# Moving the dense dot blocks three periods later and the per-unit gelu behind them in a PEER layer's gather pipeline

## The chip, the cores and the metric

The kernel runs on one core of one Trainium2 chip. The metric is the device time of one execution in microseconds. DVE is the vector engine, ACT the scalar engine, POOL the GpSimd engine, PE the tensor engine, and SP the queue that issues plain transfers.

## What is computed

One decoder layer on 256 tokens of width 2048: an input projection, a sparse attention branch and a Mamba-2 branch, a merge, and then a PEER expert layer. The change touches the PEER layer alone:

```
s1, i1 = top_k(sc[..., 0, :], 16);  s2, i2 = top_k(sc[..., 1, :], 16)     # 8 heads
cand_s = s1[..., :, None] + s2[..., None, :];  cand_i = i1 * 128 + i2
top_s, pos = top_k(cand_s, 16);  eid = take(cand_i, pos);  gate = softmax(top_s)
u = peer_u[eid]                                   # 16384 x 2048, float32
act = gelu(einsum('bthkd,btd->bthk', u, h))
out = einsum('bthk,bthkd->btd', gate * act, peer_v[eid])
```

Each token picks 16 experts in each of 8 heads. For every pick a row of `peer_u` is dotted with the token, the gelu of it is multiplied with the gate, and this weighs a row of `peer_v`.

## The kernel before

**Units, gathers, periods.** The PEER work is cut into 16 units (2 token tiles of 128 x 8 heads), and a unit has 16 picks. For pick n of 256, POOL issues an indirect transfer of 128 rows of `peer_u` into one of 4 `u_slots` (1.05 MB if all rows are fetched), and one of `peer_v` into one of 8 `v_slots`. Both come from one POOL queue in a fixed order: in the steady part the u gathers up to n+19 are issued ahead of v gather n, so the order is u(n+19), v(n), u(n+20), v(n+1) and so on. `gather_u` waits until the dot four picks earlier has freed its slot (`u_free`), `gather_v` until PE has used the slot 8 picks earlier (`v_free`). An issue that waits holds all issues behind it.

**DVE** runs the dots in order (`some_dots`, line 1751). In unit u it runs 4 dots, then `weights_of(u-1)` (lines 1770 and 1775), which waits for the gelu of unit u-1, and then the other 12 dots, with the search for later units' experts between them (`top_experts`, units 1 to 7). Some dots have work after them (`after_dot`): the gates and one-hot tiles of the dense part.

**PE** runs 64 periods, 4 for each unit. In period p = 4u+q it multiplies the 4 v slots of that quarter (line 2434, needs the weights of unit u), and then does `beside(p)`.

**The dense part.** Experts with ids of the last 24 blocks of 128 (`FIRST_DENSE` = 13312 of 16384) are not gathered: their rows are skipped by the bounds check, and the 24 blocks are loaded whole by SP, 1.05 MB each. In a dense dot block PE turns one `peer_u` block (transposes, line 1983), ACT copies the four turned parts to `u_t` (line 1240), PE multiplies (line 2347) and ACT takes the gelu of the product (line 1242). SP loads block i when PE has turned block i-2; blocks 0 and 1 are loaded ahead of the first period. After the last block SP loads `x1_back` (2.1 MB). From period 28 to 35, PE sums gates per token and block (`dense_gates`, line 2383) from one-hot tiles that ACT (`hot_of`, lines 1265 and 1269) and DVE (`last_hot_of`) make, and DVE multiplies them in (`weigh_dense`). From period 36 the 24 `peer_v` blocks are loaded and multiplied (line 2395).

**ACT's order** in a period: the copies and the gelu of the dense block, then `hots`, then at q = 1 a softmax of later gates. In a period with q = 3 the unit's gelu, `unit_gelu(u+1)`, stands ahead of the dense block of that period: 16 small copies (line 1212), a wait for all dots of unit u+1, and 16 small gelus (line 1219).

**Constants**: dense dot block b runs in period b + `U_AT`, so in periods 1 to 24. The turned picks (`turn_picks`, `copy_picks`) come in period `PICKS_AT` = 27. `gates_of(0)` follows dot `GATE_DOT` = 132. Below, L is the moment at which the last v slot of a unit's last quarter lands, and a boundary is where DVE reaches `weights_of`.

Of the kernel before, what the change touches and what calls it, by code (L numbers as in the profile page):

```python
# [22 lines left out]
DENSE = 24  # L23
# [3 lines left out]
HOT_RING = 4  # L27
# [39 lines left out]
def hybrid_block(nc, x, g_norm1, w_in, g_cq, g_ckv, w_uq, w_ukv, g_qn, g_kn, w_iq, w_o_attn,  # L67
# [63 lines left out]
    top = [(nc.sbuf_base + 63) // 64 * 64]  # L131
    most = [0]

    def sb(name, shape, dtype=F32):
        size = 4
        for s in shape[1:]:
            size *= s
        t = nc.alloc_sbuf_tensor_at(name, shape, dtype, offset=top[0])
        top[0] += (size + 31) // 32 * 32
        most[0] = max(most[0], top[0])  # L140
        return t
# [107 lines left out]
    UNITS = NT * PH  # L249
    top[0] = r_after_y  # L250
    x1 = sb("x1", [P, NT, D])
    r_keys = top[0]
# [63 lines left out]
    r_keys_t = top[0]  # L316
    u_t = sb("u_t", [P, 2, TURN * P])
    dot_junk = sb("dot_junk", [P, D], BF16)
    top[0] = r_keys
    hot_gate = sb("hot_gate", [P, 2, CHUNK, DENSE])  # L320
    top[0] = r_late
    pick_hl = sb("pick_hl", [P, 2, UNITS * PK], U32)
# [24 lines left out]
    with ExitStack() as ctx:  # L347
        def sem(name):
            return ctx.enter_context(nc.semaphore(name))
# [94 lines left out]
        ut_full = sem("ut_full")  # L444
        ut_copied = sem("ut_copied")
        ut_used = sem("ut_used")
# [3 lines left out]
        picks_back = sem("picks_back")  # L450
# [49 lines left out]
        def top_units(u):  # L500

            return range(2 * u, 2 * u + 2) if u < 8 else range(0)
# [31 lines left out]
        U_TURNS = D // (TURN * P)  # L534
        CHUNKS = T // CHUNK
        HOTS = CHUNK // HOT
        U_AT, PICKS_AT, CHUNKS_AT, DENSE_V_AT = 1, 27, 28, 36
        MERGE_DOT, GATE_DOT, WEIGH_DOT, LAST_MERGE_DOT = 149, 132, 135, 244
        CHUNKS_EACH = 2
        assert CHUNKS_EACH * HOTS == HOT_RING  # L540

        def dense_u(period):

            return period - U_AT if 0 <= period - U_AT < DENSE else None
# [342 lines left out]
        def _(act):  # L887
# [313 lines left out]
            def spread_blocks():  # L1201
                for g in range(4):
                    for i in range(4):
                        yield slice(i * GROUP, (i + 1) * GROUP), slice(g * GROUP, (g + 1) * GROUP), g, slice(4 * i, 4 * i + 4)

            def spread_gates(u):

                act.wait_ge(scaled, u + 1)
                if u >= 2:
                    act.wait_ge(weighed, u - 1)  # L1210
                for lanes, tokens, g, picks in spread_blocks():
                    act.activation(gm_s[lanes, u % 2, :, g], gate_m[tokens, u, picks], ACT.Copy)

            def unit_gelu(u):
                if u:
                    spread_gates(u)
                act.wait_ge(u_free, PK * (u + 1))
                for lanes, tokens, g, picks in spread_blocks():
                    ins = act.activation(gelu_s[lanes, u % 2, :, g], dots[tokens, u % 2, picks], ACT.Gelu)  # L1219
                ins.then_inc(gelued, 1)  # L1220

            def selected(u):

                for v in top_units(u):
                    unit_softmax(v)
# [22 lines left out]
            def copy_picks():  # L1248

                act.wait_ge(picks_turned, 1)  # L1250
                act.activation(pick_t[:, 0:4, :].rearrange("p c t -> p (c t)"), small[:, 0, :],
                               ACT.Copy).then_inc(picks_back, 1)
                act.activation(pick_t[:, 4:6, :].rearrange("p c t -> p (c t)"), small[:, 1, 0:T],
                               ACT.Copy).then_inc(picks_back, 1)
# [36 lines left out]
            act.wait_ge(spilled, 16 * NT)  # L1291
            for u in range(UNITS):
                for q in range(4):
                    if q == 3 and u + 1 < UNITS:
                        unit_gelu(u + 1)
                    if 4 * u + q == PICKS_AT:
                        copy_picks()
                    dense_blocks(4 * u + q)
                    hots(4 * u + q)
                    if q == 1:  # L1300
                        selected(u + 1)

        @block.vector
        def _(dve):
# [14 lines left out]
            def step(instruction):  # L1319
                steps.mark(instruction)  # L1320
                steps.wait()
# [486 lines left out]
            def gates_of(k):  # L1808

                now = slice(CHUNK * k % P, CHUNK * k % P + CHUNK)  # L1810
                t = CHUNK * k // P
                hg = hot_gate[:, k % 2, :, :]
                if k == 0:
                    dve.wait_ge(picks_back, 2)
                if k >= 2:
                    dve.wait_ge(hot_used, HOTS * (k - 1))
                step(dve.tensor_tensor(hg, pick_t[:, t, now].unsqueeze(2).broadcast_to([P, CHUNK, DENSE]),
                                       iota_k[:, 0:DENSE].unsqueeze(1).broadcast_to([P, CHUNK, DENSE]), ALU.is_equal))
                dve.tensor_tensor(hg, hg, pick_t[:, 4 + t, now].unsqueeze(2).broadcast_to([P, CHUNK, DENSE]),
                                  ALU.mult).then_inc(hot_gated, 1)  # L1820

            def last_hot_of(j):

                t, first = HOT * j // P, HOT * j % P
                if j < HOT_RING:
                    dve.wait_ge(ut_full, U_TURNS * DENSE)
                if j >= HOT_RING:
                    dve.wait_ge(hot_used, j - HOT_RING + 1)
                dve.tensor_tensor(hot[:, j % HOT_RING, :, :],
                                  pick_t[:, 2 + t, first:first + HOT].unsqueeze(2).broadcast_to([P, HOT, NK]),  # L1830
                                  iota_n[:, :].unsqueeze(1).broadcast_to([P, HOT, NK]),
                                  ALU.is_equal).then_inc(hot_made, 1)
# [116 lines left out]
        def _(pe):  # L1949
# [375 lines left out]
            def dense_dots(b):  # L2325

                def turn_u(c):
                    n = U_TURNS * b + c
                    if n >= 2:
                        pe.wait_ge(ut_copied, n - 1)  # L2330
                    for i in range(TURN):
                        first = (TURN * c + i) * P
                        ins = transpose_to(small[:, n % 2, i * P:(i + 1) * P], dense_raw[:, b % 2, first:first + P])
                    ins.then_inc(ut_full, 1)

                pe.wait_ge(dense_landed[b % 2], (b // 2 + 1) * 16)
                turn_u(0)
                for c in range(U_TURNS):
                    n = U_TURNS * b + c
                    if c + 1 < U_TURNS:  # L2340
                        turn_u(c + 1)
                    pe.wait_ge(ut_copied, n + 1)
                    if c == 0 and b >= 2:
                        pe.wait_ge(d_taken, b - 1)
                    for i in range(TURN):
                        kc = TURN * c + i
                        ins = pe.matmul(pair_d[:, 0, b % 2 * T:(b % 2 + 1) * T], u_t[:, n % 2, i * P:(i + 1) * P],  # L2347
                                        h2_t[:, kc, :], start=kc == 0, stop=kc == KC - 1)
                    ins.then_inc(ut_used, 1)

            def turn_picks():

                pe.wait_ge(picks_ready, 1)
                pe.wait_ge(scaled, UNITS)
                pe.wait_ge(ut_copied, U_TURNS * min(PICKS_AT - U_AT, DENSE))
                for c in range(2):
                    for t in range(NT):
                        at = (NT * c + t) * P
                        transpose_to(small[:, 0, at:at + P], pick_hlf[:, c, t * PICKS:(t + 1) * PICKS])
                for t in range(NT):  # L2360
                    ins = transpose_to(small[:, 1, t * P:(t + 1) * P],
                                       gate[:, t * PH:(t + 1) * PH, :].rearrange("p u k -> p (u k)"))
                ins.then_inc(picks_turned, 1)
# [36 lines left out]
            def beside(period):  # L2400

                if period == 0:
                    pe.wait_ge(h2_ready, NT)
                    for r in range(KC // 2):
                        turn_h2(r)
                    pe.wait_ge(h2_copied, KC // 2)
                if period == PICKS_AT:
                    turn_picks()
                    pe.wait_ge(picks_back, 2)
                if dense_u(period) is not None:  # L2410
                    dense_dots(dense_u(period))
                for c in range(CHUNKS_EACH * (period - CHUNKS_AT), CHUNKS_EACH * (period - CHUNKS_AT + 1)):
                    if 0 <= c < CHUNKS:
                        dense_gates(c)
                for i in dense_v(period):
                    dense_sums(i)
# [53 lines left out]
```

## Time and profile before

| | |
|---|---|
| median of 3 runs | 2566.66 us (2564.42 to 2571.09) |
| profiled execution | 2564.42 us, its span 2562.7 us |
| busy share of the span | PE 83%, DVE 66%, ACT 38%, POOL 34% |
| PEER gathers and dots | from about 1290 us to the end |
| indirect and other POOL transfers | 445.34 MB |
| chain that ended last | PE 50%, DMA 24%, DVE 9%, POOL 7% of the span |

The page's shares are those of the whole span; the part that the change touches begins at about 1365 us and there the mix is another one, so it has to be read from stretches of the trace.

### The profile page before, as it was taken

The page shows a single profiled execution, that of the slowest core. Times are in us where ns is not written, and L with a number is a line of the kernel's source. Part 1 is how long each engine was busy: PE and PEld are TensorE (multiplying, and loading weights), DVE is VectorE, ACT ScalarE, POOL GpSimd, SP SyncE. Part 2 cuts the span into 40 slices and gives each one's busy share as a digit, 9 for nine tenths or more (in the row PEclk, how much of TensorE's full clock was granted, in tenths as well). Part 3 has the DMA queues.
Part 4 walks back from the last instruction along what each step waited for, and adds up shares of the span by engine and source line. Part 5 has one row for each costly group of instructions (what it writes and reads, how often), then busy time and mean ns, then how long its engine had stood idle before and what let it go on. Part 6 is the DMA issues. An engine that isn't in the chain of part 4 may idle for free.

```text
span 2562.7 us, 34647 instructions
## 1 busy us (share of the span) xinstructions
PE 2125.6 (83%) x11839; PEld 1581.7 (62%) x11839; DVE 1689.1 (66%) x2780; ACT 973.6 (38%) x1860; POOL 873.9 (34%) x632
## 2 busy tenths in 40 slices
PE   7999999999999999999995666677746877675756
PEld 6899888888888888878993444444524532221211
DVE  5888647766767766775687777667777754444452
ACT  4465545545545545545443222122327611110010
POOL 1400011000000000130025665556667655554574
PEclk9999999999999999999997888888976778897978
DMA  5444556665665665646689999999999999999998
GB/s 179 132 153 143 162 179 186 195 190 165 195 189 168 199 188 164 197 155 238 212 307 393 375 409 392 401 384 372 398 386 389 384 401 406 407 406 389 390 401 339
DMA packets 218940, 725.07 MB, mean 283 GB/s; under 512 B 32520, under 2 KB 67712, under 8 KB 157568
## 3 DMA queue, kind: packets, MB, share of 16 engines
q0 software_dynamic: 75584, 445.34, 44.0%
q1 hardware_dynamic: 142752, 278.14, 33.3%
q8 instruction: 59, 0.97, 0.1%
q14 instruction: 49, 0.40, 0.0%
q10 hardware_dynamic: 496, 0.23, 0.0%
HBM read 823.52 MB, written 4.26 MB: 323 GB/s over the span
## 4 chain that ended last, share of the span: by engine, by line
PE 50%; DMA 24%; DVE 9%; issue 8%; POOL 7%; ACT 1%; POOLq 0%; DVEq 0%; ACTq 0%
DMA u_slots<-in_peer_u_dram,eid 15%; DMA v_slots<-in_peer_v_dram,v_eid 9%; PE accA L1973 5%; PE accA L1975 4%; PE accA L1974 4%; PE accB L1973 4%; PE accB L1975 4%; PE accB L1974 4%; POOL v_slots L842 4%; POOL u_slots L818 3%; DVE dot_junk L1751 2%; PE accB L1967 2%; PE accB L1965 2%; PE accB L1966 2%; PE small L1983 2%
## 5 line engine op out<-in xcount | busy, mean ns | idle before, releaser
L1751 DVE CUSTOM_DVE_ANT_0 dot_junk<-u_slots,h 128x2048 bf16<-128x2048 f32 x240 | 549.9, 2291 | 360.9 <-DMA u_slots<-in_peer_u_dram,eid 341.9
L1312 DVE TENSOR_TENSOR w_lo<-w_raw,w_hi 128x1024 fp32r<-128x1024 f32 (+1 forms) x409 | 508.2, 1252 | 280.2 <-ACT w_hi L895 278.9
L895 ACT ACTIVATE w_hi<-w_raw 128x1024 fp32r<-128x1024 f32 (+1 forms) x420 | 442.1, 1057 | 404.4 <-PE accB L1975 121.5
L818 POOL DMA_INDIRECT u_slots<-in_peer_u_dram,eid x256 | 338.2, 1321 | 452.7 <-DVE dots L1751 308.3
L842 POOL DMA_INDIRECT v_slots<-in_peer_v_dram,v_eid x252 | 402.8, 1598 | 103.2 <-issue 88.2
L2434 PE MATMUL accA<-v_slots,weight 128*32 128x512 f32 x512 | 108.5, 994 | 207.8 <-DMA v_slots<-in_peer_v_dram,v_eid 192.2
L2434 PE MATMUL small<-v_slots,weight 128*32 128x512 f32 x496 | 102.7, 896 | 175.7 <-DMA v_slots<-in_peer_v_dram,v_eid 175.7
L1219 ACT ACTIVATE gelu_s<-dots 32x4 f32<-32x4 f32 x256 | 52.9, 207 | 457.0 <-DVE dots L1751 454.2
L2347 PE MATMUL pair_d<-h_t,u_t 128*128 128x256 f32 x768 | 180.1, 382 | 10.1 <-ACT u_t L1240 9.1
L2434 PEld LDWEIGHTS accA<-v_slots,weight 128*32 128x32 f32 x512 | 21.3, 153 | 257.3 <-issue 257.3
L787 POOL TENSOR_TENSOR y_skip<-x_tok,per_head_g 128x512 f32<-128x512 f32 x16 | 24.2, 1528 | 423.8 <-ACT x_tok L1123 423.8
L1240 ACT ACTIVATE u_t<-small 128x512 f32<-128x512 f32 x96 | 54.8, 596 | 295.4 <-PE small L1983 254.2
L2434 PEld LDWEIGHTS small<-v_slots,weight 128*32 128x32 f32 x496 | 20.5, 141 | 233.6 <-issue 233.6
L2347 PEld LDWEIGHTS pair_d<-h_t,u_t 128*128 128x128 f32 x768 | 140.2, 190 | 31.9 <-ACT u_t L1240 13.9
L1973 PE MATMUL accA<-w_hi,act_hi 128*128 128x512 f32 x352 | 142.0, 403 | 7.1 <-DVE w_lo L1312 3.6
L1965 PE MATMUL accB<-act_hi,w_hi 128*128 128x256 f32 x512 | 145.1, 283 | 1.7 <-ACT ya L1076 1.1
L1966 PE MATMUL accB<-act_lo,w_hi 128*128 128x256 f32 x512 | 144.8, 283 | 0.0
L1967 PE MATMUL accB<-act_hi,w_lo 128*128 128x256 f32 x512 | 144.8, 283 | 0.0
L1975 PE MATMUL accA<-w_hi,act_lo 128*128 128x512 f32 x352 | 138.8, 394 | 0.0
L1974 PE MATMUL accA<-w_lo,act_hi 128*128 128x512 f32 x352 | 138.7, 394 | 0.0
L1973 PE MATMUL accB<-w_hi,act_hi 128*128 128x512 f32 (+1 forms) x352 | 137.6, 391 | 0.0
L1975 PE MATMUL accB<-w_hi,act_lo 128*128 128x512 f32 (+1 forms) x352 | 135.7, 386 | 0.0
(444 smaller groups left out, 4760.6 us busy)
## 6 DMA issues: line engine op xcount, KB each, us to landing
w_raw<-in_w_in_dram SPq DMA_DIRECT2D x168, 512.0 KB, 3.6
w_raw<-in_w_in_dram SPq DMA_DIRECT2D x128, 256.0 KB, 2.9
w_raw<-in_w_o_ssm_dram SPq DMA_DIRECT2D x64, 512.0 KB, 4.8
dense_raw<-in_peer_u_dram SPq DMA_DIRECT2D x24, 1024.0 KB
dense_raw<-in_peer_v_dram SPq DMA_DIRECT2D x24, 1024.0 KB
w_raw<-in_w_o_attn_dram SPq DMA_DIRECT2D x32, 512.0 KB, 3.8
w_raw<-in_w_out_dram SPq DMA_DIRECT2D x32, 512.0 KB, 4.4
w_raw<-in_w_peer_q_dram SPq DMA_DIRECT2D x32, 512.0 KB, 5.9
```

Of the source, the lines that this page charges most:

```text
L818: pool.indirect_dma_start(u_slots[:, n % U_RING, :], None, peer_u[0], bass.IndirectOffsetOnAxis(ap=eid[:, u, k:k + 1], axis=0), bounds_che ...
L842: pool.indirect_dma_start(v_slot(n), None, peer_v[0], bass.IndirectOffsetOnAxis(ap=v_eid[:, u, m // 4, m % 4:m % 4 + 1], axis=0), bounds_c ...
L895: act.activation(w_hi[:, slot, :, 0:w], w_raw[:, slot, :, 0:w], ACT.Copy).then_inc(hi_split, 1)
L1312: dve.tensor_tensor(w_lo[:, slot, :, 0:w], w_raw[:, slot, :, 0:w], w_hi[:, slot, :, 0:w].bitcast(F32), ALU.subtract).then_inc(lo_split, 1)
L1751: dve.tensor_tensor_reduce(dot_junk[:, :] if i >= PK else slot, slot, h2[:, u // PH, :], 1.0, 0.0, ALU.mult, ALU.add, dots[:, u % 2, k:k + ...
L1965: pe.matmul(o, wh, ah, start=start and c % 2 == 0, stop=False, skip_group_check=True)
L1966: pe.matmul(o, wh, al, start=False, stop=False, skip_group_check=True)
L1973: pe.matmul(o, ah, wh, start=start, stop=False)
L1974: pe.matmul(o, ah, wl, start=False, stop=False)
L1975: ins = pe.matmul(o, al, wh, start=False, stop=stop)
L2347: ins = pe.matmul(pair_d[:, 0, b % 2 * T:(b % 2 + 1) * T], u_t[:, n % 2, i * P:(i + 1) * P], h2_t[:, kc, :], start=kc == 0, stop=kc == KC - 1)
L2434: ins = pe.matmul(ps[g * GROUP:(g + 1) * GROUP, c % 2, :], weight[:, u % 2, q, g, :], v_slot(n + g)[:, c * BANK:(c + 1) * BANK], start=h = ...
```

## The change

The first dense dot block moves from period 1 to period 4, so the last one moves from 24 to 27. `unit_gelu(u+1)` and `copy_picks` move behind the whole last period of a unit, its dense block and one-hot tiles included. In period 27, PE does the dense block ahead of `turn_picks`, and no longer waits there for ACT's copy. `turn_picks` now waits for all 96 copies. `hot_gate` moves from the storage of `h2` to that of `u_t`, for which `gates_of(0)` waits until the last product has used `u_t`; it comes one dot earlier (131). `last_hot_of` loses a wait that the new one implies.

```
-    top[0] = r_keys
+    top[0] = r_keys_t
     hot_gate = sb("hot_gate", [P, 2, CHUNK, DENSE])
...
-        U_AT, PICKS_AT, CHUNKS_AT, DENSE_V_AT = 1, 27, 28, 36
-        MERGE_DOT, GATE_DOT, WEIGH_DOT, LAST_MERGE_DOT = 149, 132, 135, 244
+        U_AT, PICKS_AT, CHUNKS_AT, DENSE_V_AT = 4, 27, 28, 36
+        MERGE_DOT, GATE_DOT, WEIGH_DOT, LAST_MERGE_DOT = 149, 131, 135, 244
...
                 for q in range(4):
-                    if q == 3 and u + 1 < UNITS:
-                        unit_gelu(u + 1)
-                    if 4 * u + q == PICKS_AT:
-                        copy_picks()
                     dense_blocks(4 * u + q)
                     hots(4 * u + q)
                     if q == 1:
                         selected(u + 1)
+                if u + 1 < UNITS:
+                    unit_gelu(u + 1)
+                if 4 * u + 3 == PICKS_AT:
+                    copy_picks()
...
                 if k == 0:
+                    dve.wait_ge(ut_used, U_TURNS * DENSE)
                     dve.wait_ge(picks_back, 2)
...
-                if j < HOT_RING:
-                    dve.wait_ge(ut_full, U_TURNS * DENSE)
...
-                pe.wait_ge(ut_copied, U_TURNS * min(PICKS_AT - U_AT, DENSE))
+                pe.wait_ge(ut_copied, U_TURNS * DENSE)
...
+                if dense_u(period) is not None:
+                    dense_dots(dense_u(period))
                 if period == PICKS_AT:
                     turn_picks()
-                    pe.wait_ge(picks_back, 2)
-                if dense_u(period) is not None:
-                    dense_dots(dense_u(period))
```

## Rows read from the trace of the kernel before

**Rows 1.** The page, part 2: DMA share and rate in 40 slices.

```profile
DMA  5444556665665665646689999999999999999998
GB/s 179 132 153 143 162 179 186 195 190 165 195 189 168 199 188 164 197 155 238 212 307 393 375 409 392 401 384 372 398 386 389 384 401 406 407 406 389 390 401 339
```

**Rows 2.** Windows of two units: PE, PEld, DVE, ACT, POOL busy; clock, DMA share, GB/s.

```profile
1607.90:1691.60 83.70, 59.04 (x320) 36.28 (x316) 57.49 (x133) 20.40 (x58) 42.91 (x33) 0.82 0.98 386
...
1847.00:1919.60 72.60, 36.76 (x219) 19.88 (x220) 59.21 (x139) 14.79 (x48) 47.96 (x32) 0.79 0.97 386
```

**Rows 3.** Waits of POOL, 1450 to 1920 us: total, times, longest.

```profile
POOL u_slots L818 <- DVE dots L1751: 117.9, 32, 7.0
```

**Rows 4.** Timeline of PE in period 11 (q = 3): start, duration, work, [idle before].

```profile
1603.09 3.62 PE L2434 MATMUL accA<-v_slots,weight 128*32 128x512 f32 x16 [5.73 <-DMA v_slots<-in_peer_v_dram,v_eid]
...
1608.36 1.09 PE L1983 MATMUL small<-ident,dense_raw 128*128 128x128 f32 x8
...
1614.13 3.62 PE L2347 MATMUL pair_d<-h_t,u_t 128*128 128x256 f32 x16
```

**Rows 5.** Timeline of ACT around the same period.

```profile
1597.67 3.46 ACT L1212 ACTIVATE gm_s<-gate_m 32x4 f32<-32x4 f32 x16
1601.14 3.48 ACT L1219 ACTIVATE gelu_s<-dots 32x4 f32<-32x4 f32 x16
...
1617.79 0.38 ACT L1242 ACTIVATE dense_head<-pair_d 128x256 f32<-128x256 f32 x1 [2.86 <-PE pair_d L2347]
```

**Rows 6.** Timeline of DVE: dot, the weights' first step, next dot.

```profile
1605.42 2.29 DVE L1751 CUSTOM_DVE_ANT_0 dot_junk<-u_slots,h 128x2048 bf16<-128x2048 f32 x1 [3.90 <-DMA u_slots<-in_peer_u_dram,eid]
...
1607.64 0.17 DVE L1770 TENSOR_TENSOR share_s<-gelu_s,gm_s 128x16 f32<-128x16 f32 x1
...
1612.23 2.28 DVE L1751 CUSTOM_DVE_ANT_0 dot_junk<-u_slots,h 128x2048 bf16<-128x2048 f32 x1
```

**Rows 7.** Timeline of POOL at that boundary.

```profile
1606.56 2.02 POOL L842 DMA_INDIRECT v_slots<-in_peer_v_dram,v_eid  x1 [0.30 <-issue]
...
1610.18 0.99 POOL L842 DMA_INDIRECT v_slots<-in_peer_v_dram,v_eid  x1 [0.30 <-issue]
```

**Rows 8.** Chain that ended last: u gathers issued at three boundaries (start, us).

```profile
1527.17 17.72 DMA u_slots<-in_peer_u_dram,eid
...
1608.88 17.81 DMA u_slots<-in_peer_u_dram,eid
...
1773.97 15.11 DMA u_slots<-in_peer_u_dram,eid
```

**Rows 9.** Timeline of PE: first product of periods 7, 19 and 27.

```profile
1521.33 3.54 PE L2434 MATMUL accA<-v_slots,weight 128*32 128x512 f32 x16 [6.14 <-DMA v_slots<-in_peer_v_dram,v_eid]
...
1767.45 3.36 PE L2434 MATMUL accA<-v_slots,weight 128*32 128x512 f32 x16 [6.12 <-DMA v_slots<-in_peer_v_dram,v_eid]
...
1914.28 3.33 PE L2434 MATMUL accA<-v_slots,weight 128*32 128x512 f32 x16 [12.38 <-DMA v_slots<-in_peer_v_dram,v_eid]
```

**Rows 10.** Windows where the queue ran thin, columns as in rows 2.

```profile
1420.00:1428.00 8.00, 0.00 (x0) 0.00 (x0) 6.63 (x6) 3.16 (x16) 6.71 (x3) 0.64 0.78 280
```

**Rows 11.** The same, after picks work on DVE.

```profile
1912.00:1916.00 4.00, 1.73 (x11) 0.50 (x15) 3.71 (x5) 0.00 (x0) 2.71 (x2) 0.50 0.52 213
1916.00:1920.00 4.00, 4.00 (x34) 1.44 (x26) 3.75 (x6) 0.00 (x0) 3.69 (x2) 0.85 0.97 289
```

**Rows 12.** Timeline of DVE before the thin stretch.

```profile
1898.96 2.29 DVE L1751 CUSTOM_DVE_ANT_0 dot_junk<-u_slots,h 128x2048 bf16<-128x2048 f32 x1
1909.82 2.29 DVE L1751 CUSTOM_DVE_ANT_0 dot_junk<-u_slots,h 128x2048 bf16<-128x2048 f32 x1 [0.25 <-DVE pick_hlf L1805]
```

**Rows 13.** Timeline of ACT in period 31, and of DVE at weights 8.

```profile
1973.50 3.48 ACT L1219 ACTIVATE gelu_s<-dots 32x4 f32<-32x4 f32 x16 [1.04 <-DVE dots L1751]
...
1986.52 1.15 ACT L1269 ACTIVATE hot<-hot,iota_k 128x1024 f32<-128x1024 f32 x1
1995.19 0.17 DVE L1770 TENSOR_TENSOR share_s<-gelu_s,gm_s 128x16 f32<-128x16 f32 x1
```

## The prediction

> **What bounds the kernel now.** I read the page's DMA line first [rows 1]. From the 21st slice on (about 1350 us) the DMA share is 9 tenths in every slice, at 372 to 409 GB/s, while in the slices before it is 4 to 8 tenths. The reader should see that the PEER part is bound by its transfers: PE and DVE both have idle time there, and the bytes do not depend on the order of the work. The change moves no bytes in or out. So it can only gain what DMA time is idle now, and it loses whatever idle time it makes.
>
> Then windows by unit [rows 2]. A unit takes 72.6 to 83.7 us; DVE is busy for 57.5 to 59.2 us of it, so it has 13 to 26 us of idle time in each unit. The DMA share is 0.97 to 0.98 at 386 GB/s: some 2 us idle in a unit, and some more lost to thin flow.
>
> Then the waits of POOL [rows 3]: between 1450 and 1920 us it waits 117.9 us in 32 waits for dots to free a u slot. This is the link that matters. POOL issues u and v gathers alternately in one queue, 4 u slots deep. If DVE stands still, at most four pairs of gathers remain on their way. After them nothing is issued, v gathers neither, for they stand behind the waiting u gather. So the question for each part is how long DVE stands still and how long the issued gathers last.
>
> **Price of a gather.** A gather fetches 13312/16384 of its rows if the picks are spread evenly, 0.85 MB, which at the 405 GB/s of the full slices [rows 1] is an estimate of 2.1 us; a dense block of 1.05 MB takes 2.6 us.
>
> **Part 1: the unit's gelu behind the dense block.** Take period 11 as the pattern. Now, ACT makes the gate copies and gelus of the unit at 1597.67 to 1604.62, ahead of PE's product with the last v slots at 1603.09 [rows 4, 5]. All dots it needs are done by then. DVE ends its dot at 1607.7 and does the weights at 1607.64 without a wait [rows 6]: the gelu costs nothing today. Queued order explains why DVE is there: dot 16w+19, the last before `weights_of(w)`, uses the u gather issued right behind the last v gather of period 4w-1. So DVE comes to the weights 4.6 us after L (1607.7 less 1603.09).
>
> With the change ACT first serves the whole dense block of that period. PE needs 5.3 us for the v product (1603.09 to 1608.36) and 9.4 us to the end of the dense products (1617.75) [rows 4]; ACT's gelu of the block ends at 1618.17 [rows 5]. Only then come 3.46 + 3.48 us of small copies and gelus [rows 5], to 1625.1, or L + 22.0. DVE, which stands at L + 4.6, now waits 17.4 us. Queued behind it: the weights, the first part of the expert search, and all further dots; POOL waits for those dots, and PE for the weights of period 4w.
>
> How much of 17.4 us is covered? The u gather issued just after the last dot (1608.88) lands 17.81 us later, at 1626.7 [rows 8], and the v gather issued behind it (1610.18, [rows 7]) lasts 2.1 us more: the transfers run dry at 1628.8. They start again when the next dot has freed a slot. From the weights to the next dot's start are now 4.6 us (1607.64 to 1612.23 [rows 6]), the dot takes 2.45 us with its read-out, so it ends at 1632.2. A second dot follows at once, and this holds POOL: a POOL issue that starts during a dot ends some 0.87 us after the dot (1606.56 + 2.02 = 1608.58 against the dot's end at 1607.71), where one beside no dot takes 0.99 us [rows 6, 7]. So the first new gather gets off at 1632.2 + 2.45 + 0.87 = 1635.5: 6.7 us of idle transfers.
>
> The same working for the first of these boundaries: L = 1521.33 [rows 9], gelu at 1543.3, restart 10.4 us later at 1553.7, dry at 1527.17 + 17.72 + 2.1 = 1547.0 [rows 8]: 6.7 us. For the fourth: L = 1767.45, restart at 1799.9, dry at 1773.97 + 15.11 + 2.1 = 1791.2: 8.7 us. Five boundaries are of this kind (units 2 to 6, periods 7, 11, 15, 19, 23), at 7.3 us on average: **+36 us**. Bounds: if the restart needs no second dot and counts from the first dot's start, 1.8 us each (9 us); if nothing covers the stall, 17.4 us each (87 us). I take the value worked out, since both its ends are rows of this trace.
>
> The Trainium skill bears on the restart. "SBUF — State Buffer", section "Who interferes with whom", has it that GpSimd's descriptor writing is locked out by DVE's two-port modes, and that an instruction with two SBUF inputs collides only with GpSimd's reads; by that the dot would not hold POOL, and each restart would come 2.3 us sooner, 12 us less in the sum. The trace disagrees, with 2.02 against 0.99 us, so the sum goes by the rows.
>
> After the restart DVE runs dots back to back to catch up, and each of them lets only about one issue through. Such a stretch is in the trace: after picks work on DVE that delays a dot from 1901.25 to 1909.82 [rows 12] the transfers fall to 213 and 289 GB/s in two slices of 4 us [rows 11]. DVE lags 17.4 - 7 = 10 us behind and has 13 to 26 us of idle time in a unit, so it recovers within the unit. I take 1 us for each of five units, **+5 us** (0 to 15).
>
> Unit 7 (period 27) has more in its way: gelu at L + 22.0, then `copy_picks`, `gates_of(0)` and the weights, small operations for which I put 1 us each as an estimate, so 1914.28 [rows 9] + 25.0 = 1939.3; two dots and the hold (5.8 us) take it to 1945.1. Against that, the last issue comes at L + 5.8 = 1920.1 as in the pattern, lands 15.1 to 17.8 us later [rows 8], one v gather adds 2.1, and `x1_back` (2.1 MB, 5.2 us) is loaded just then: dry at 1942.5 to 1945.2. **+2 us** (0 to 8).
>
> Units 8 and 9 (periods 31, 35) only swap gelu and one-hot tiles on ACT. Now gelus and tiles end at 1987.7, and DVE wants the weights at 1995.19 [rows 13]; in the other order the gelus end at about the same 1987.7. Cover 7.5 us, cost nothing; without that cover the 7 us of gelus would fall on DVE. From unit 10 on ACT has nothing in between, and nothing changes.
>
> **Part 2: dense blocks three periods later.** Three block loads (3 x 2.6 = 7.8 us) leave the first three dense periods for a later, full stretch. In those periods unit 1's search, with one dot between its parts, makes DVE the pace: in 1420 to 1428 DVE is busy 6.63 of 8 us and the DMA share is 0.78 [rows 10]. Where DVE paces, a load taken away only leaves the transfers idle; where the gathers pace, it comes back. **+3 us** (0 to 7.8). At the other end the three blocks of periods 25 to 27 come near the thin stretch at 1912 to 1932, whose first two slices lose 3.1 us (213 and 289 GB/s against 410, 4 us each) [rows 11] and which I put at 5.9 us as a whole; DVE will itself be late there, so I count only **-3 us** (-5.9 to 0).
>
> **Part 3: the rest.** `gates_of(0)` one dot earlier, its wait on `ut_used`, and the dropped waits of `last_hot_of` and of PE in period 27 go together at nothing. `ut_used` is complete 8 us before the `picks_back` wait ends; PE's next work after period 27 waits for weights anyway. The ACT wait that the change removes for dense blocks (gelus ahead of them) is small: PE waits for a v landing after each dense block (5.73 us in [rows 4]), and this hides it. The changed place of `hot_gate` costs no instruction.
>
> **Sum.** 36 + 5 + 2 + 3 - 3 = +43 us on the profiled execution's 2564.4: 2607.4. That execution is 2.2 us below the median of the runs shown, so on the median's footing 2609.6; I give 2608, as DMA loss already present in a unit may be counted twice by a little.
>
> **The rivals.**
>
> *The issued gathers cover the stall.* If the queue after 1608.88 is deeper than I read it, or POOL restarts at once, the stall falls into DVE's idle time, 13 to 26 us in a unit. For it: DVE has 26 us idle in one of the units, 13 in the other [rows 2]. Against it: an idle DVE in the trace is idle because it waits for landings, and [rows 8] show landings that end before the stall does. Time: 2567 + 5 for the odd parts = 2567 to 2574. Chance 0.12, of it 0.10 within 0.3%.
>
> *Faster.* One mechanism, in periods 25 to 27: the three later blocks fill the thin stretch of 1912 to 1932 and take back its 5.9 us, while the gathers at the start run ahead by their 7.8 us. Time: 2566.7 - 7.8 = 2559 or, by the stretch alone, 2561. It decides only if the stall at the boundaries costs under some 1 us each, which [rows 5, 8] speak against. Chance 0.06.
>
> *DVE becomes the bound.* A unit then takes DVE's 57.5 us plus 17.4 us of stall plus its waits for landings, none of which is shared: all of 17.4 us at six boundaries, 104 us, 2671. For it: the thin stretch shows that a DVE delay of 8.6 us already costs 5.9 us [rows 11, 12]. Against it: for most units 57.5 + 17.4 = 75 us is less than 80. Half of it is possible: 2625 to 2650. Chance 0.12.
>
> *The change does not do what it says:* if the gelu ended before the dense block after all. ACT's order in the code leaves no way to that.
>
> **How the numbers follow.** My forecast (slower by 15 to 60 us) has 0.70, the rivals 0.12, 0.06 and 0.12. A measurement of this kernel tells about 0.3% (7.7 us) from no change. Slower: 0.70 + 0.12 + 0.02 = 0.84; the same 0.10; faster 0.06. The range leaves out the faster case and the lower half of the covered one, and the upper part of the last: 2575 to 2640.
>
> **What would show it.** At the weights (line 1770) of units 2 to 7 DVE waits some 17 us for the gelus of line 1219 over 90 us in all, where it waits for nothing there now [rows 6]. About 20 us after L the DMA share drops in a 4 us slice to under 0.5, once in each of these units, and the same for POOL's waits on dots. Units 2 to 6 are longer by 7 to 9 us each; units 9 to 15 are as long as before. If the wait is there but no DMA gap, the cover was misread. If the gap is 15 us, the restart was. If the stretch before period 7 grows by more than 8 us, part 2 was.

## The result and the profile after

The changed kernel takes 2640.9 us (median of 4 runs) against 2568.9 us (median of 4 runs) of the kernel before: a ratio of 1.027 (95% interval 1.023 to 1.031), 2.7% slower. One of its four executions was slow, at 5611.9 us, and stands in that median; the other three took 2630.9, 2638.8 and 2642.9 us, and the ratio is worked out from these. On the footing of the prediction, 2566.7 us, the ratio gives 2636 us, where 2608 was forecast: inside the range of 2575 to 2640 us, but near its upper end. DVE's wait at the weights and the direction came as forecast; the loss is 72 us by the medians, 70 us with the median of those three, 74.5 us by the spans of the two profiles (2637.2 less 2562.7), where the sum had 43 us.

First the page's DMA share and rate of the kernel after, the lines to set beside [rows 1].

```profile
DMA  5454556566566565566788978977989999999998
GB/s 183 123 164 128 177 182 197 163 190 199 167 191 194 164 199 191 165 223 208 265 343 333 403 309 329 406 316 304 388 330 354 363 401 414 401 406 397 385 404 337
```

From the 21st to the 32nd slice the rate is now 304 to 363 GB/s in nine of twelve slices; from the 33rd on it is as before. Then DVE at the first boundary (the start of the weights of unit 2, to set beside [rows 6]): start, duration, work, [idle before it and its releaser].

```profile
1523.83 2.29 DVE L1752 CUSTOM_DVE_ANT_0 dot_junk<-u_slots,h 128x2048 bf16<-128x2048 f32 x1 [3.00 <-DMA u_slots<-in_peer_u_dram,eid]
1544.29 0.18 DVE L1771 TENSOR_TENSOR share_s<-gelu_s,gm_s 128x16 f32<-128x16 f32 x1 [18.15 <-ACT gelu_s L1219]
...
1548.88 2.28 DVE L1752 CUSTOM_DVE_ANT_0 dot_junk<-u_slots,h 128x2048 bf16<-128x2048 f32 x1
1551.31 2.29 DVE L1752 CUSTOM_DVE_ANT_0 dot_junk<-u_slots,h 128x2048 bf16<-128x2048 f32 x1
```

The last v gather of period 7 is multiplied from 1521.45 on, so the gelus end at L + 22.8 us (22.0 were forecast), and DVE waits 18.15 us. The waits of units 2 to 6 are 18.15, 18.32, 17.65, 18.72 and 17.43 us, 90.3 us in all. What POOL does meanwhile (to set beside [rows 7]):

```profile
1527.00 0.99 POOL L818 DMA_INDIRECT u_slots<-in_peer_u_dram,eid  x1 [2.73 <-DVE dots L1752]
1528.56 0.99 POOL L842 DMA_INDIRECT v_slots<-in_peer_v_dram,v_eid  x1 [0.57 <-issue]
1552.04 2.43 POOL L818 DMA_INDIRECT u_slots<-in_peer_u_dram,eid  x1 [22.49 <-PE accB L2433]
1554.77 0.99 POOL L842 DMA_INDIRECT v_slots<-in_peer_v_dram,v_eid  x1 [0.30 <-issue]
```

POOL issues nothing for 22.5 us. The releaser named is PE, but this POOL issue waits for a dot's slot; the wait ends with the dot that started at 1548.88 and is done at 1551.2, 0.9 us before the issue's record starts. And the transfers, in windows of 4 us at that boundary (columns as in [rows 2]):

```profile
1536.00:1540.00 4.00, 0.98 (x5) 0.53 (x3) 0.00 (x0) 2.84 (x14) 0.00 (x0) 1.00 0.80 332
1540.00:1544.00 4.00, 0.00 (x0) 0.00 (x0) 0.00 (x0) 3.79 (x19) 0.00 (x0) 0.54 0.20 82
1544.00:1548.00 4.00, 2.69 (x16) 0.72 (x20) 3.33 (x19) 0.24 (x2) 0.00 (x0) 0.50 0.04 14
1548.00:1552.00 4.00, 4.00 (x29) 1.19 (x22) 3.86 (x10) 0.00 (x0) 0.00 (x0) 0.68 0.00 0
1552.00:1556.00 4.00, 3.75 (x23) 3.16 (x21) 3.85 (x15) 1.68 (x3) 3.42 (x2) 1.00 0.23 41
1556.00:1560.00 4.00, 4.00 (x22) 3.55 (x21) 3.85 (x3) 0.60 (x1) 3.63 (x2) 1.00 0.89 346
```

Taking the shares as full time, they run out at about 1541 and start again at about 1555: some 14 us idle, where the prediction had 6.7. The last two gathers before the gap, issued at 1527.00 (u) and 1528.56 (v), with their time from issue to landing at the end of the line, and the whole window from the last issue to the next one:

```profile
u_slots<-in_peer_u_dram,eid POOLq DMA_INDIRECT x1, 18.0
v_slots<-in_peer_v_dram,v_eid POOLq DMA_INDIRECT x1, 18.3
```

```profile
1528.56:1552.04 23.48, 14.90 (x79) 8.75 (x78) 7.22 (x28) 8.88 (x37) 0.99 (x2) 0.78 0.49 200
```

So they land at 1545.0 and 1546.9, although the engines are nearly idle from 1541 on. Two units of the kernel after, against [rows 2], from weights to weights:

```profile
1636.65:1729.70 93.05, 58.79 (x320) 36.17 (x320) 57.45 (x133) 20.40 (x58) 49.01 (x32) 0.79 0.85 343
...
2140.65:2593.80 453.15, 293.71 (x1145) 106.88 (x1144) 219.77 (x201) 37.68 (x183) 270.94 (x187) 0.82 1.00 403
```

The first is the unit that took 83.7 us before: 9.4 us longer, with DVE's busy time the same (57.45 against 57.49 us). The second reaches from unit 9's weights to those of the last unit. It took 452.8 us before: no change there. The loss is all in front of it.

### The profile page after: what moved, and what is told of

Read it like the earlier page. It is cut to its first block, busy times and chain, and to the rows that moved or that the text cites. A ratio compares the mean times of both kernels' runs of the same rounds, so it can differ in the third digit from the quotient of the medians.

```text
span 2637.2 us, 34646 instructions
## 1 busy us (share of the span) xinstructions
PE 2145.1 (81%) x11839; PEld 1590.6 (60%) x11839; DVE 1689.8 (64%) x2780; ACT 973.6 (37%) x1860; POOL 909.9 (35%) x632
## 2 busy tenths in 40 slices
DMA packets 218940, 725.07 MB, mean 275 GB/s; under 512 B 32520, under 2 KB 67712, under 8 KB 157568
## 4 chain that ended last, share of the span: by engine, by line
PE 52%; DMA 20%; POOL 9%; DVE 8%; issue 8%; ACT 2%; POOLq 0%; DVEq 0%; ACTq 0%
DMA v_slots<-in_peer_v_dram,v_eid 11%; DMA u_slots<-in_peer_u_dram,eid 9%; PE accA L1973 4%; PE accA L1975 4%; PE accA L1974 4%; POOL v_slots L842 4%; PE accB L1973 4%; PE accB L1975 4%; PE accB L1974 4%; POOL u_slots L818 4%; DVE dot_junk L1752 3%; PE accB L1967 2%; PE accB L1966 2%; PE accB L1965 2%; PE small L1983 2%
## 5 line engine op out<-in xcount | busy, mean ns | idle before, releaser
L818 POOL DMA_INDIRECT u_slots<-in_peer_u_dram,eid x256 | 389.2, 1520 | 493.3 <-DVE dots L1752 278.7
L842 POOL DMA_INDIRECT v_slots<-in_peer_v_dram,v_eid x252 | 388.1, 1540 | 101.0 <-issue 89.9
L2347 PEld LDWEIGHTS pair_d<-h_t,u_t 128*128 128x128 f32 x768 | 140.5, 190 | 27.6 <-ACT u_t L1240 11.7
```

Of the source, the lines that this page charges most:

```text
L818: pool.indirect_dma_start(u_slots[:, n % U_RING, :], None, peer_u[0], bass.IndirectOffsetOnAxis(ap=eid[:, u, k:k + 1], axis=0), bounds_che ...
L842: pool.indirect_dma_start(v_slot(n), None, peer_v[0], bass.IndirectOffsetOnAxis(ap=v_eid[:, u, m // 4, m % 4:m % 4 + 1], axis=0), bounds_c ...
```

## The experiments

**The gelu put back.** The changed kernel, with the gelu ahead of the last dense block again.

```
                 for q in range(4):
+                    if q == 3 and u + 1 < UNITS:
+                        unit_gelu(u + 1)
                     dense_blocks(4 * u + q)
...
-                if u + 1 < UNITS:
-                    unit_gelu(u + 1)
                 if 4 * u + 3 == PICKS_AT:
                     copy_picks()
```

> The changed kernel with the unit's gelu put back ahead of the last dense block of the unit; the later dense blocks, the later picks copy, the moved gate storage all stay. Theory A (the stall of DVE at the weights is the whole loss): 2567 to 2580 us, no wait of DVE at the weights in units 2 to 6. Rival B (the later dense blocks cost a good part, as their loads leave a stretch that DVE paces for a full one): 2590 us or more, with no wait at the weights either.

Measured: 2575.0 us against 2571.2 us, ratio 1.0021 (1.0011 to 1.0030). Rival B falls. The order of ACT carries nearly all of the loss; the later dense blocks and what goes with them carry 0.2% or 5.4 us, 9.3 us between the two profiles. Where these come from, its windows tell. First, from the weights of unit 6 to those of unit 7:

```profile
1847.30:1932.60 85.30, 68.17 (x390) 44.81 (x382) 59.87 (x141) 25.43 (x70) 52.51 (x37) 0.92 0.96 384
```

This takes 85.3 us against 72.6 us in [rows 2]; the weights of units 2 and 6 start at 1526.02 and 1847.00 us against 1525.93 and 1846.72 before. So the three blocks taken from the front bring nothing there, and cost where they are added. The front stretch, in the kernel before and in the kernel after:

```profile
1400.00:1440.00 40.00, 21.21 (x120) 11.29 (x120) 32.44 (x65) 11.23 (x44) 25.91 (x16) 0.74 0.93 349
```

```profile
1400.00:1440.00 40.00, 10.42 (x64) 2.65 (x64) 33.84 (x69) 9.76 (x38) 25.75 (x16) 0.65 0.82 292
```

The block loads are gone, POOL issues 16 gathers in both, and the share falls from 0.93 to 0.82. Where the loads arrive, from the weights of unit 6 to those of unit 8, in the kernel before and with the gelu put back:

```profile
1846.72:1995.19 148.47, 90.40 (x581) 57.02 (x581) 112.38 (x209) 67.02 (x198) 105.34 (x69) 0.75 0.98 388
```

```profile
1847.00:2005.03 158.03, 126.04 (x757) 84.99 (x749) 113.72 (x212) 76.20 (x214) 104.45 (x69) 0.80 0.97 384
```

POOL issues 69 gathers in both. The second window is 9.6 us longer and moves 3.1 MB more (384 x 158.03 less 388 x 148.47), which is the three loads; at 386 GB/s these take 8 us. The rest, some 1.5 us, goes with a share of 0.97 in place of 0.98.

**The gelu moved alone.** The kernel before, with that one step.

```
                 for q in range(4):
-                    if q == 3 and u + 1 < UNITS:
-                        unit_gelu(u + 1)
...
+                if u + 1 < UNITS:
+                    unit_gelu(u + 1)
```

> The kernel before with only the gelu moved behind the unit's last dense block; dense blocks stay in periods 1 to 24. Theory A: waits of 17 to 19 us at the weights of units 2 to 6, one of some 5 us in unit 1, none in unit 7, which has no dense block in period 27. At 10 to 12 us each for five, 2615 to 2630 us. Rival B: well under 2610 us.

Measured: 2632.0 us against 2571.2, ratio 1.0232 (1.0213 to 1.0252). The median lies 2 us above theory A's interval, and rival B falls again. DVE waits 17.9 to 18.9 us at the weights of units 2 to 6, as expected, but two other waits were not: 2.6 us in unit 1, where some 5 us were expected, and 10.6 us in unit 7, where none was. In unit 7 the gelus stand behind the copy of the picks, which comes only at 1987.5; they end at 1996.5. The parts of 2.3% and 0.2% make up the 2.7% within their intervals, though not exactly: the late gelu of unit 1 is in this kernel alone, as the change takes the dense block of period 3 away.

**The gate copies ahead, the gelus behind.**

```
-                if u:
-                    spread_gates(u)
                 act.wait_ge(u_free, PK * (u + 1))
...
+                    if q == 3 and u + 1 < UNITS:
+                        spread_gates(u + 1)
                     dense_blocks(4 * u + q)
```

> The changed kernel with the 16 small copies of the gates (3.5 us) put ahead of the last dense block, and only the 16 gelus behind it. Theory A, with a loss that grows as long as the stall: the gelus end 3.5 us sooner at six boundaries, 21 us less than the changed kernel, 2613 to 2622 us. Rival C (what costs is the restart behind the stall, the POOL issue held by dots, and not the length): less than 8 us gained, 2630 us or more.

Measured: 2618.3 us, ratio 1.0182 (1.0164 to 1.0199). In theory A's interval, with five boundaries that wait where six were expected. The wait at the first boundary:

```profile
1539.31 0.18 DVE L1771 TENSOR_TENSOR share_s<-gelu_s,gm_s 128x16 f32<-128x16 f32 x1 [14.27 <-ACT gelu_s L1217]
```

On average 4.2 us came off each of five stalls, 21 us, and the profiled span is 20 us shorter (2617.0 against 2637.2): of the last 4 us of the stall nothing is covered. Rival C falls.

**The gelu in the middle of the dense block.** This measures the cover itself.

```
                     act.activation(u_t[:, n % 2, :], small[:, n % 2, :], ACT.Copy).then_inc(ut_copied, 1)
+                    if c == 1 and after_two is not None:
+                        unit_gelu(after_two)
...
-                    dense_blocks(4 * u + q)
+                    dense_blocks(4 * u + q, u + 1 if q == 3 else None)
...
-                if u + 1 < UNITS:
+                if u + 1 < UNITS and dense_u(4 * u + 3) is None:
                     unit_gelu(u + 1)
```

> The changed kernel with the unit's gelu (its gate copies too) put between the second and the third copy of the unit's last dense block. The gelus then end near L + 14 us and DVE waits 9 to 10 us at the weights of six boundaries. It tells how much of a stall the issued gathers cover. If they cover 10.7 us, as the prediction's steps have it (17.4 less 6.7), nothing is lost: 2570 to 2580 us, as with the gelu put back. If they cover about 7 us, as the straight line through the changed kernel (18 us) and the one with early gate copies (14.5 us) says, 2 to 4 us are lost at each of six: 2586 to 2598 us.

Measured: 2597.8 us, ratio 1.0117 (1.0100 to 1.0133), against 1.0021 with no stall. DVE waits at five boundaries, none of them in unit 7. So a stall of this length does cost, and the cover of 10.7 us that the prediction's steps contain is refuted. This kernel also delays the third and fourth copy of the dense block by the 7 us of the gelus, which can be a part of its loss; the kernel with a lead of 17, below, has nearly the same stall without that. First the wait, then the windows:

```profile
1533.34 0.18 DVE L1773 TENSOR_TENSOR share_s<-gelu_s,gm_s 128x16 f32<-128x16 f32 x1 [10.08 <-ACT gelu_s L1219]
```

```profile
1532.00:1536.00 4.00, 2.02 (x5) 1.66 (x6) 2.27 (x11) 2.33 (x9) 0.00 (x0) 0.75 0.95 381
1536.00:1540.00 4.00, 3.62 (x17) 2.71 (x19) 4.00 (x16) 0.38 (x1) 0.00 (x0) 0.82 0.33 137
1540.00:1544.00 4.00, 4.00 (x38) 1.61 (x31) 3.71 (x12) 0.00 (x0) 2.60 (x2) 1.00 0.08 35
1544.00:1548.00 4.00, 3.75 (x21) 3.15 (x20) 3.85 (x8) 1.68 (x3) 3.49 (x2) 1.00 0.89 299
```

They run out at about 1537, 12 us after the last v issue at 1525.67, as in the changed kernel (about 1541, after 1528.56), though DVE ends its wait 11 us sooner. What is left of the gap is DVE's way from the weights to the first dot's end, and the issue.

**A shorter lead of u over v.** Two kernels, with the gelu left where the change has it. The lead decides when the dot ahead of the weights comes, counted from L.

```
-                ahead = ... n + min(LEAD + 1, PK - 3 + (n - V_RING) // 2)
+                ahead = ... n + min((PK if n < 12 * PK else LEAD + 1), PK - 3 + (n - V_RING) // 2)
```

The second has `PK + 2` in place of `PK`.

> The changed kernel with u gathers 15 instead of 19 picks ahead of the v gathers up to v gather 192, so that the dot ahead of the weights comes four pairs of gathers later against the unit's last v gather. Theory A: the gelus at L + 22 us are ready when DVE comes to the weights; its waits of 18 us fall to under 3 us and the time to 2570 to 2590 us. Rival D (the late weights cost through PE, which stands 8 us ahead of each first period of a unit, and through the v slots that it frees late): PE waits longer still, and the time stays above 2610 us.

> The changed kernel with u gathers 17 instead of 19 picks ahead up to v gather 192. The dot ahead of the weights then comes two pairs of gathers, some 9 to 10 us, later against L, so the stall falls from 18 to 8 or 9 us with the gelu left where the change has it. If the cover is some 6.5 us whatever shortens the stall: 2 to 3 us lost at each boundary, 2586 to 2600 us, near the kernel with the gelu in the middle of the dense block. If the gelu's place counts in itself (PE's late weights): above 2605 us.

Measured: 2582.2 us, ratio 1.0045 (1.0028 to 1.0061) with a lead of 15; 2583.0 us, ratio 1.0063 (1.0045 to 1.0080) with 17, 3 us under its interval. The waits of DVE at the weights between 1450 and 1950 us with a lead of 17, and PE's for the weights in the whole PEER part with 15:

```profile
DVE share_s L1771 <- ACT gelu_s L1219: 43.8, 5, 10.0
```

```profile
PE accA L2433 <- DVE weight L1776: 98.6, 8, 18.9
```

With 15 the gelus are as late as in the changed kernel, and PE waits for weights 98.6 us in all and up to 18.9 us at once (69.5 and 18.2 us in the changed kernel); still five sixths of the loss are gone. So late weights cost little through PE (rival D falls); they cost through DVE standing still. What a shorter lead is worth by itself, with the gelu in its old place, was not tried.

**One dot in the place of two behind the stall.**

```
-                    n = 1 if u == 1 else 2
+                    n = 1 if u == 1 or dotted[0] == 4 else 2
```

> The changed kernel with one dot instead of two between the first and the second part of the expert search, so that the first POOL issue behind the stall is not begun during a second dot. Units 2 to 7. If a dot holds POOL's issue, the transfers start again 2.3 us sooner at five boundaries: 8 to 12 us less than the changed kernel, 2624 to 2631 us. If the hold at the restart is of no weight, as the transfers are made up later or DVE's lag counts alone: within 4 us of the changed kernel.

Measured: 2634.4 us (2627.4 to 2639.2), ratio 1.0261 (1.0242 to 1.0280). The hold itself is there: POOL's first issue behind the stall now takes 0.99 us in place of 2.43.

```profile
1551.80 0.99 POOL L818 DMA_INDIRECT u_slots<-in_peer_u_dram,eid  x1 [21.91 <-DVE dots L1752]
1553.09 2.96 POOL L842 DMA_INDIRECT v_slots<-in_peer_v_dram,v_eid  x1 [0.30 <-issue]
```

But the v issue behind it now falls into a dot and takes 2.96 us. The profiled execution was 11.5 us shorter than the changed kernel's (2627.4 against 2638.9), the median is 4.4 us below the changed kernel's 2638.8, between the two expectations, and the ratios do not differ beyond their intervals. It stays open what the hold is worth.

**The kernel before, with its dots placed otherwise.** The kernel before, with one dot first in the search as above, and a dot between the two units' id copies on DVE.

```
-                    n = 1 if u == 1 else 2
+                    n = 1 if u == 1 or dotted[0] in (4, 15) else 2
...
                     for u in units:
+                        if u != units[0]:
+                            between()
                         for lanes, ids in spread(u):
```

> The kernel before with one dot instead of two at the first place of the search, and with a dot between the two units' id copies (6.2 us at a stretch on DVE), so that no stretch of DVE keeps a slot from POOL for so long. If the thin flow after those copies (2 to 4 us in a unit) comes from the stretch, 5 to 15 us less than before: 2553 to 2566 us. If it only moves, no change within 4 us.

Measured: 2566.3 us against 2569.1, ratio 0.9984 (0.9976 to 0.9993). Shorter by 2.8 us at the medians. The interval of the ratio leaves out 1, but the gain is under 0.2%, and less than the 5 us expected at least: it lies within the 4 us that were expected if the thin flow only moves.

## Why the prediction was right or wrong

The forecast was 15 to 60 us slower. The measured 69 us (2636 less 2567) are more; they lie inside the range only because it took in the upper part of a rival's band (2625 to 2650 us), and that rival's mechanism did not happen. That much is luck.

The loss against the stall, all from the profiles. The time between the weights of units 2 and 6 covers four unit lengths; it is 320.8 us before (1525.93 to 1846.72).

| kernel | mean wait at units 2 to 6, us | between weights 2 and 6, us | lost for each unit, us |
|---|---|---|---|
| gelu put back | 0 | 321.0 | 0.0 |
| lead 15 | under 1 | 323.0 | 0.6 |
| lead 17 | 8.8 | 328.2 | 1.8 |
| gelu in the middle | 9.2 | 332.2 | 2.8 |
| gate copies ahead | 13.9 | 348.5 | 6.9 |
| one dot first | 16.1 | 354.7 | 8.5 |
| the change | 18.1 | 366.3 | 11.4 |
| gelu moved alone | 18.3 | 365.9 | 11.3 |

From 9 us on, a microsecond of stall costs about one: the line through the last five rows reaches nothing lost at 6 to 7 us. This is the cover, and what the rest of the unit makes up for is in it.

- *The transfers are the bound and the bytes fixed.* Held: 725.07 MB in both pages, and the time follows the idle DMA.
- *The gelus end at L + 22.0, and DVE waits 17.4 us.* Held: L + 22.8 at the first boundary, and 18.1 us on average. The rival in which the change would not do what it says is out.
- *The issued gathers last until 17.8 + 2.1 us after the last issues.* **This step failed.** As landings the two numbers held: at the first boundary the last gathers landed at 1545.0 and 1546.9, where 1544.9 and 1547.0 were worked out. What failed is the reading of the last landing as the moment at which the transfers run dry. With nothing issued behind, the share is 0.80 in 1536 to 1540, 0.20 in 1540 to 1544 and 0.04 in 1544 to 1548: the share is a mean over 16 DMA engines, so for the last 6 us before the landing only a few of them still had work. The bytes tell it better: from the last v issue on 4.7 MB were moved (200 GB/s for 23.48 us), and at the 401 to 414 GB/s of full slices these last 11.3 to 11.7 us, to about 1540. That the last gathers took 18.0 and 18.3 us with nothing behind them, as one took 17.72 in the full queue [rows 8], speaks against the thought that landings come late because later gathers share the engines. Why the work of the engines ends so unevenly is open.
- *The restart.* It was priced right: 1553.7 was worked out, and the issue that restarts the flow ended at 1554.5 (1552.04 + 2.43), with the gelus 1 us later than forecast. So the gap is 14 us and not 6.7. The prediction had put a gap of 15 us down to the restart; it was the other end.
- *7.3 us for a unit, and 1 us for thin flow behind.* Measured 11.4 us. It is less than the gap of 14 us, since the rest of a unit runs fuller than before: a unit before ran at 386 GB/s [rows 2], and the longer one moved its bytes (343 GB/s for 93.05 us) outside the gap, in some 79 us, at about 404. The 36 + 5 us should have been 5 x 11.4 = 57.
- *Unit 7 at 2 us.* Too small. With the gelu put back, the kernel after ends 65.2 us sooner by the profiles (2637.2 less 2572.0); less 57 for five boundaries, 8 us remain for unit 7. DVE stands there for 14.9 us, ahead of `gates_of(0)` and not at the weights (9.05 us with the gelu put back, in the row shown under part 2; in the kernel before it does not wait there):

```profile
1996.69 0.56 DVE L1819 TENSOR_TENSOR hot_gate<-pick_t,iota_k 128x384 f32<-128x384 f32 x1 [14.88 <-ACT pick_t L1253]
```

- *Units 8 and 9 at nothing; the end unchanged.* Held: 453.15 against 452.8 us.
- *Part 2, +3 at the front and -3 at the back.* The front end was right in kind and too small: the three loads leave a stretch that DVE paces, nothing is gained there, and the share falls to 0.82 instead, so all of their 7.8 us is lost, the upper bound of that term. The -3 was wrong in sign. The blocks of periods 25 to 27 do not fill the thin stretch; the unit takes 12.7 us more, of which 3.1 come back by unit 8. In all +5 us by the timed runs, 9 by the profiles, for 0 in the sum; 8 of the 9.6 us more between the weights of units 6 and 8 are the time of the three loads: the same 7.8 us, seen where it is paid. DVE waits there for the copied picks, which come behind the added dense block, with the gelu put back too:

```profile
1931.27 0.56 DVE L1819 TENSOR_TENSOR hot_gate<-pick_t,iota_k 128x384 f32<-128x384 f32 x1 [9.05 <-ACT pick_t L1253]
```

- *The picks copy and the waits of `gates_of(0)` at nothing.* Not right, by this row: with the gelu back in its old place 9.05 us of DVE's time go into that wait. It costs little in the whole: of the 9.6 us that units 6 and 7 take longer, all but some 1.5 us are the bytes of the added loads.
- *The dot's hold on POOL's issue.* It was seen again: 2.43 and 2.96 us beside a dot, 0.99 us beside none; its worth in the whole is open. The prediction set this against the Trainium skill, "SBUF — State Buffer", section "Who interferes with whom". But by that section a two-input DVE instruction does collide with GpSimd's reads of SBUF, and these issues read their ids (`eid`, `v_eid`) from there. So the rows do not contradict the rule as such, only the step from it to "the dot would not hold POOL"; which port is behind the hold no run here shows.
- *The rivals.* "The issued gathers cover the stall" is out: the gap is there. "Faster" is out: the later blocks fill nothing, and the gathers at the start do not run ahead. "DVE becomes the bound" named the band in which the time fell (half of its cost, 2625 to 2650 us) at a chance of 0.12, but its mechanism did not happen: DVE is busy for 57.45 of 93.05 us.

The prediction's high bound for a stall that nothing covers, 17.4 us a unit, was fair; the truth was two thirds of it.

## What to carry to other kernels

A wait that costs nothing today can be the one place where two engines' orders fit. Before an operation is moved on a helper engine, ask who consumes it, when that consumer comes to it, and what that consumer frees. Here a 7 us group of tiny operations that ends some 21 us later than before (L + 22.8 against L + 1.5) stopped the slots, and with them the gather queue, once in each of five units. How long a queue lasts once its issuer stops should be read from the bytes still to be moved, or from a stretch in which the issuer did stop. The time to landing of the last gather overstates it (18 us against 12 here), even where it is forecast exactly: it tells when the last piece arrives, not how long the engines are full.

Moving transfers from a stretch that another engine paces into one that they pace is a loss of their whole time, even with the bytes unchanged: here 8 us for three loads of 1.05 MB.

## What was not expected

A cover of only 6 to 7 us, from a queue of four u and four v gathers in which a landing takes 15 to 18 us. And that the queue does not stop at once: at the boundary shown the share goes from 0.80 over 0.20 and 0.04 to 0.00 in windows of 4 us, and comes back over 0.23 and 0.89.
